# RWKV mixer behind its scan: gate layers and head norm merged into one block, the gate's mix moved to GpSimd beside the scan

## The edit

The token shift and the mix for the gate move from VectorE behind the scan to GpSimd inside it: four operations for one tile of 512 tokens in each of the steps 2 to 9, in a tile of their own, behind that step's staging copies. Steps 10 to 13 take half of the products of values and bonus with them. The gate's first weights are loaded during the scan into a scratch tile of the inverses, once these are done. The gate's two layers and the norm by heads become one block: TensorE does the gate's layers while VectorE and ScalarE do the sums and squares; the gain is multiplied in by GpSimd before the scaling and not behind it, into another tile; the addition of values times bonus moves from VectorE to GpSimd; and the split of the gated result into high and low part, which was the head of `dense`, is made in this block. The first weights of the output layer are loaded in it too.

```diff
-def token_shift(B, name, xx):
-    nc, ALU = B.nc, B.ALU
-    with nc.Block() as block:
-        @block.vector
-        def _(dve):
-            nc.vector.tensor_tensor(xx[:, :, 1:], B.xT[:, :, 0:SEQ - 1], B.xT[:, :, 1:], ALU.subtract)
-            nc.vector.tensor_scalar(xx[:, :, 0:1], B.xT[:, :, 0:1], -1.0, None, ALU.mult)
-def mix(B, which, xx, mixed):
-    nc, ALU = B.nc, B.ALU
-    with nc.Block() as block:
-        @block.vector
-        def _(dve):
-            for k in range(KD):
-                nc.vector.scalar_tensor_tensor(out=mixed[:, k], in0=xx[:, k], scalar=B.cols("rw_mu_2", which * KD + k, 1), in1=B.xT[:, k],
-                                               op0=ALU.mult, op1=ALU.add)
-def lora(B, name, mixed, w1, w2, rank, parts, middle, bias, last_func, out):
...
         rwkv_operands(B, AR, K, Bt, Vn, bonus, scale, l_dram, xt_dram, x_dram)
         B.recycle()
-        wkv(B, AR, K, Bt, Vn, scale, l_dram, xt_dram, x_dram)
+        mixed_g = sb(st, "mixed_g", [P, KD, SEQ])
+        tmp = sb(st, "wkv_tmp", [P, 2, 1024])
+        g_w1 = tmp[:].rearrange("p a n -> p (a n)")[:, 0:KD * 160].rearrange("p (k n) -> p k n", n=160)
+        wkv(B, AR, K, Bt, Vn, scale, l_dram, xt_dram, x_dram, bonus, mixed_g, tmp, g_w1)
         B.recycle()
-        xx, gate, y = K, At, R.rearrange("p u (c d) -> p u c d", d=HD)
-        token_shift(B, "rw_shift1", xx)
-        mix(B, 5, xx, Bt)
-        lora(B, "rw_g", Bt, "rw_g1_2", "rw_g2_2", 160, 2, ACT.Sigmoid, None, ACT.Copy, gate)
-        with ExitStack() as s2:
...
-            @block.gpsimd
-            def _(pool):
-                for u in range(KD):
-                    v = Vn[:, u].rearrange("p (c q) d -> p c q d", q=2)
-                    by_chunk = bonus[:, u].rearrange("p q c -> p c q").unsqueeze(3).broadcast_to([P, NCH // 2, 2, HD])
-                    nc.gpsimd.tensor_tensor(v, v, by_chunk, ALU.mult).then_inc(valued, 1)
-                pool.wait_ge(gain_loaded, 32)
-                for u in range(KD):
-                    pool.wait_ge(scaled, u + 1)
-                    nc.gpsimd.tensor_tensor(y[:, u], y[:, u], gain[:, u:u + 1].broadcast_to([P, NCH, HD]), ALU.mult).then_inc(gained, 1)
-            @block.vector
-            def _(dve):
-                chain = Chain(dve, chain_sem)
-                for u in range(KD):
-                    nc.vector.tensor_reduce(sums[:, 0, u], y[:, u], mybir.AxisListType.X, ALU.add).then_inc(summed, 1)
-                dve.wait_ge(summed, KD)
-                chain.link(nc.vector.tensor_scalar(sums[:, 0], sums[:, 0], 1.0 / HD, None, ALU.mult))
-                for u in range(KD):
-                    nc.vector.tensor_tensor(y[:, u], y[:, u], over_d(sums[:, 0, u]), ALU.subtract).then_inc(centred, 1)
-                    if u >= 1:
-                        dve.wait_ge(squared, u)
-                        nc.vector.tensor_reduce(sums[:, 1, u - 1], sq[:, (u - 1) % 2], mybir.AxisListType.X, ALU.add).then_inc(varied, 1)
-                dve.wait_ge(squared, KD)
-                nc.vector.tensor_reduce(sums[:, 1, KD - 1], sq[:, (KD - 1) % 2], mybir.AxisListType.X, ALU.add).then_inc(varied, 1)
-                dve.wait_ge(rooted, 1)
-                dve.wait_ge(centred, KD)
-                chain.link(nc.vector.reciprocal(rstd[:], rstd[:]))
-                def finish(u):
-                    dve.wait_ge(gained, u + 1)
-                    dve.wait_ge(valued, u + 1)
-                    nc.vector.tensor_tensor(y[:, u], y[:, u], Vn[:, u], ALU.add).then_inc(added, 1)
-                def take(u):
+        def out_loads(wt, i):
+            return [(wt[:, :, :], w_o[:, :, bass.ds(i * 256, 256)])]
+        ohi, olo = sb(st, "ohi", [P, KD, SEQ], F32R), sb(st, "olo", [P, KD, SEQ], F32R)
+        quarters = lambda T: T[:].rearrange("p k c -> p (k c)").rearrange("p (s k c) -> p s k c", s=2, c=256)
+        early = EarlyWeights(B, "rw_out", st, KD, 256, out_loads, tile=quarters(Bt)[:, 0])
+        rwkv_result(B, AR, K, Vn, bonus, mixed_g, g_w1, ohi, olo, early)
+        dense(B, "rw_out", KD // 2, 2, KD, P, P, out_loads, None, dve_body=add_deepnorm(B), xhi=ohi, xlo=olo, is_split=True, early=early,
+              slots=(quarters(K)[:, 0], quarters(K)[:, 1]))
+def rwkv_result(B, AR, K, Vn, bonus, mixed_g, g_w1, ohi, olo, early):
+    nc, A, ACT, ALU = B.nc, B.A, B.ACT, B.ALU
+    RP, PQ = 80, KD // 2
+    gate, y = AR[:, 0], AR[:, 1].rearrange("p u (c d) -> p u c d", d=HD)
+    yg = K[:].rearrange("p u (c d) -> p u c d", d=HD)
+    over_d = lambda T: T.unsqueeze(2).broadcast_to([P, NCH, HD])
+    with ExitStack() as st:
+        sb = lambda name, shape: st.enter_context(nc.sbuf_tensor("rwy_" + name, shape, F32))
+        sums, rstd, gain = sb("sums", [P, 2, KD, NCH]), sb("rstd", [P, KD, NCH]), sb("gain", [P, KD, HD])
+        sq = sb("sq", [P, 2, NCH, HD])
+        w2, hid = sb("w2", [RP, 2, D]), sb("hid", [RP, 2, SEQ])
+        ps = st.enter_context(nc.psum_tensor("rwy_ps", [P, 4, SEQ], F32))
+        psO = st.enter_context(nc.psum_tensor("rwy_psO", [P, 2, SEQ], F32))
+        psH = st.enter_context(nc.psum_tensor("rwy_psH", [RP, 2, SEQ], F32))
+        sem = lambda name: B.sem("rwy_" + name)
+        w2_loaded, gain_loaded, hidden, activated, produced, gate_taken = sem("w2_loaded"), sem("gain_loaded"), sem("hidden"), sem("activated"), sem("produced"), sem("gate_taken")
+        summed, centred, squared, varied, rooted, chain_sem = sem("summed"), sem("centred"), sem("squared"), sem("varied"), sem("rooted"), sem("chain")
+        valued, gained, scaled, added, turned, gated, hi_done = sem("valued"), sem("gained"), sem("scaled"), sem("added"), sem("turned"), sem("gated"), sem("hi_done")
+        block = st.enter_context(nc.Block())
+        @block.sync
+        def _(sp):
+            sp.dma_start(w2[:], A["rw_g2_2"][0].rearrange("(k p) n -> p k n", p=RP)).then_inc(w2_loaded, 16)
+            g = A["rw_lnx_g_2"][0].rearrange("(u e d) -> e u d", e=2, d=HD)
+            for e in range(2):
+                sp.dma_start(gain[e * HD:(e + 1) * HD], g[e:e + 1].broadcast_to([HD, KD, HD])).then_inc(gain_loaded, 16)
+            early.load(sp)
+        @block.tensor
+        def _(pe):
+            for m in range(2):
+                for k in range(KD):
+                    last = nc.tensor.matmul(psH[:, m], g_w1[:, k, m * RP:(m + 1) * RP], mixed_g[:, k], start=(k == 0), stop=(k == KD - 1))
+            last.then_inc(hidden, 1)
+            def produce(u):
+                if u >= 2:
+                    pe.wait_ge(gate_taken, u - 1)
+                for m in range(2):
+                    last = nc.tensor.matmul(psO[:, u % 2], w2[:, m, u * P:(u + 1) * P], hid[:, m], start=(m == 0), stop=(m == 1))
+                last.then_inc(produced, 1)
+            def turn(u):
+                pe.wait_ge(added, u + 1)
+                if u >= 4:
+                    pe.wait_ge(gated, u - 3)
+                for c in range(NCH):
+                    for e in range(2):
+                        h = slice(e * HD, (e + 1) * HD)
+                        last = nc.tensor.matmul(ps[h, u % 4, c * CH:(c + 1) * CH], y[:, u, c], B.ident[:, h], start=True, stop=True)
+                last.then_inc(turned, 1)
+            pe.wait_ge(w2_loaded, 16)
+            pe.wait_ge(activated, 1)
+            for u in range(KD + 4):
+                if u < KD:
+                    produce(u)
+                if u >= 4:
+                    turn(u - 4)
+        @block.scalar
+        def _(act):
+            def square(u):
+                act.wait_ge(centred, u + 1)
+                if u >= 2:
+                    act.wait_ge(varied, u - 1)
+                nc.scalar.activation(sq[:, u % 2], y[:, u], ACT.Square).then_inc(squared, 1)
+            for u in range(6):
+                square(u)
+            act.wait_ge(hidden, 1)
+            nc.scalar.activation(hid[:], psH[:], ACT.Sigmoid).then_inc(activated, 1)
+            for u in range(6, KD):
+                square(u)
+            act.wait_ge(varied, KD)
+            nc.scalar.activation(rstd[:], sums[:, 1], ACT.Sqrt, scale=1.0 / HD, bias=B.eps_gn[:, 0:1]).then_inc(rooted, 1)
+            def take_gate(u):
+                act.wait_ge(produced, u + 1)
+                nc.scalar.activation(gate[:, u], psO[:, u % 2], ACT.Copy).then_inc(gate_taken, 1)
+            for u in range(KD + 4):
+                if u < KD:
+                    take_gate(u)
+                if u >= 4:
+                    act.wait_ge(gated, u - 3)
+                    nc.scalar.activation(ohi[:, u - 4], gate[:, u - 4], ACT.Copy).then_inc(hi_done, 1)
+        @block.vector
+        def _(dve):
+            chain = Chain(dve, chain_sem)
+            for u in range(KD):
+                nc.vector.tensor_reduce(sums[:, 0, u], y[:, u], mybir.AxisListType.X, ALU.add).then_inc(summed, 1)
+            dve.wait_ge(summed, KD)
+            chain.link(nc.vector.tensor_scalar(sums[:, 0], sums[:, 0], 1.0 / HD, None, ALU.mult))
+            for u in range(KD):
```

(130 more changed lines are left out.)

1 line of the change is left out of this document (removed).

## The program it belongs to

```python
def rwkv7_time_mix(x, mu, w_rkv, w_o, ..., g1, g2, ..., r_k, lnx_g, lnx_b, v_first, value_mix):
    xx = jnp.pad(x, ((0, 0), (1, 0), (0, 0)))[:, :-1] - x
    xm = x[None] + xx[None] * mu[:, None, None, :]
    ...
    xv, xw, xa, xg = xm[2], xm[3], xm[4], xm[5]
    ...
    g = jax.nn.sigmoid(xg @ g1) @ g2                     # 1024 -> 160 -> 1024
    ...
    y = wkv7_scan(rh, decay, kh, vh, -kk, kk * ah)
    ym = jnp.mean(y, -1, keepdims=True)                  # over the 64 of a head
    yv = jnp.mean(jnp.square(y - ym), -1, keepdims=True)
    y = (y - ym) * lax.rsqrt(yv + RW_GN_EPS) * lnx_g.reshape(H, N) + lnx_b.reshape(H, N)
    y = y + jnp.sum(rh * kh * r_k, -1, keepdims=True) * vh
    out = (y.reshape(B, S, D).astype(x.dtype) * g) @ w_o
    return out, v_first
```

## The kernel as it stood

| what | us |
|---|---|
| median of 3 runs (lowest to highest) | 4028.33 (4026.57 to 4030.95) |
| the profiled execution | 4022.71, span 4020.9 |
| VectorE, ScalarE, GpSimd, TensorE busy, share of the span | 33%, 25%, 9%, 84% |
| scan, 3060 to 3120 us: TensorE busy of 60 us; GpSimd; VectorE | 56.8; 18.4; 22.7 |
| 3184 to 3250 us (last step and a half of the scan, then shift, mix and gate's layers): TensorE busy of 66 us | 42.5, granted clock 0.84 |
| 3250 to 3296 us (norm and turn, head of the output layer): VectorE busy of 46 us; TensorE; GpSimd | 43.2; 11.4; 22.3 |
| granted clock of TensorE in 3250 to 3296; 3296 to 3314; 3314 to 3360 | 0.68; 0.78; 1.00 |
| TensorE in the gate: first layer, second layer; the turns of the norm | 15.4, 14.0; 11.4 |
| VectorE: token shift, mix | 4.4, 5.4 |
| start of the norm's sums | at 3250.7 |
| split of the gated result at the head of `dense`, one tile: ScalarE; VectorE | 0.61; 0.68 |

### Its profile

One profiled execution on the slowest core, in us unless ns is written; L12 is line 12 of the kernel. 1 busy time (PEld: TensorE's weight loads), 2 busy tenths in 40 slices (PEclk: granted clock), 3 DMA queues, 4 the chain that ended last, 5 costly groups with the idle time before them and its releaser, 6 DMA issues. The chain is left out here.

```text
span 4020.9 us, 44366 instructions
## 1 busy us (share of the span) xinstructions
PE 3358.5 (84%) x17211; PEld 2133.2 (53%) x17211; DVE 1307.9 (33%) x2014; ACT 1008.5 (25%) x1698; POOL 367.7 (9%) x601
## 2 busy tenths in 40 slices
PE   7968889999896999999768777977979757978985
PEld 5735566878664787876523222334669734323322
DVE  3133334332545433224431000126955253101113
ACT  2213332221334222124321111113422222111111
POOL 1002220000300000000000000011213120000000
PEclk9869999999998999999889889988989978989997
DMA  7124433323311333232079999831121015999993
GB/s 184 32 81 167 163 95 84 93 82 86 94 39 50 89 93 95 68 105 74 32 298 391 393 392 393 308 123 40 53 72 23 20 45 218 387 392 392 386 392 124
DMA packets 442083, 668.39 MB, mean 166 GB/s; under 512 B 86676, under 2 KB 310849, under 8 KB 440649
## 3 DMA queue, kind: packets, MB, share of 16 engines
q1 hardware_dynamic: 415833, 600.40, 43.0%
q0 software_dynamic: 11936, 34.85, 2.9%
q10 hardware_dynamic: 14160, 30.94, 2.1%
HBM read 630.98 MB, written 35.13 MB: 166 GB/s over the span
## 5 line engine op out<-in xcount | busy, mean ns | idle before, releaser
L1828 PE MATMUL moe_ps<-moe_wgu,moe_xbT 128*64 128x512 f32 x2496 | 601.2, 638 | 124.0 <-DMA moe_wdn<-in_moe_w_down 122.8
L1828 PEld LDWEIGHTS moe_ps<-moe_wgu,moe_xbT 128*64 128x64 f32 x2496 | 189.8, 147 | 527.1 <-issue 525.6
L1839 PE MATMUL moe_ps<-moe_wdn,moe_hT 128*64 128x512 f32 x1248 | 285.0, 598 | 36.9 <-ACT moe_hT L1895 36.9
L181 PE MATMUL ffn_in_ps<-ffn_xhi,ffn_in_whi 128*128 128x512 f32 x704 | 280.6, 399 | 14.1 <-DVE ffn_xlo L323 14.1
L182 PE MATMUL ffn_in_ps<-ffn_xlo,ffn_in_whi 128*128 128x512 f32 x704 | 280.1, 398 | 0.0
L183 PE MATMUL ffn_in_ps<-ffn_xhi,ffn_in_wlo 128*128 128x512 f32 x704 | 279.9, 398 | 0.0
L2002 DVE TENSOR_TENSOR moe_gated_h<-moe_gated_h,moe_ps 128x256 f32<-128x256 f32 x78 | 32.8, 421 | 690.2 <-ACT moe_gated_h L1892 690.2
L1892 ACT ACT_TABLE_LOAD x78 | 100.1, 1283 | 469.0 <-issue 469.0
L1839 PEld LDWEIGHTS moe_ps<-moe_wdn,moe_hT 128*64 128x64 f32 x1248 | 82.7, 136 | 189.1 <-issue 133.6
L2006 DVE COPY moe_y<-moe_ps 128x512 f32<-128x512 f32 x78 | 53.9, 692 | 345.2 <-PE moe_ps L1839 345.2
L181 PEld LDWEIGHTS ffn_in_ps<-ffn_xhi,ffn_in_whi 128*128 128x128 f32 x704 | 133.3, 189 | 47.9 <-issue 15.6
(11 more groups left out here) (659 smaller groups left out, 6210.7 us busy)
## 6 DMA issues: line engine op xcount, KB each, us to landing
moe_wgu<-in_moe_w_gu SPq DMA_DIRECT2D x64, 4096.0 KB, 32.0
moe_wdn<-in_moe_w_down SPq DMA_DIRECT2D x64, 2048.0 KB, 31.9
ffn_came<-in_ffn_w_in SPq DMA_DIRECT2D x88, 512.0 KB, 5.0
na_modw<-in_ada_w SPq DMA_DIRECT2D x10, 4096.0 KB, 12.4
expert_rows<-moe_y ACTq DMA_DIRECT2D x156, 128.0 KB, 6.2
da_in_w<-in_attn_w_qkv SPq DMA_DIRECT2D x12, 1024.0 KB, 5.2
ro_w<-in_rw_w_rkv SPq DMA_DIRECT2D x24, 512.0 KB, 4.4
ffn_came<-in_ffn_w_out SPq DMA_DIRECT2D x8, 1408.0 KB, 7.2
```

The costliest lines, as they stand in the source:

```text
L181: nc.tensor.matmul(ps[0:width, slot * tiles + o], whi[:, slot, k, cols], xhi[:, k], start=(k == 0), stop=False)
L1828: last = nc.tensor.matmul(psGU[q * BLK:(q + 1) * BLK], xbT[:, k], cols[:, q], start=(k == 0), stop=(k == KD - 1))
L1839: last = nc.tensor.matmul(psY[q * BLK:(q + 1) * BLK], hT[:, k % 2, (k // 2) * BLK:(k // 2 + 1) * BLK], wdn[:, s, k, q * 512:(q + 1) * 512] ...
```

## On the chip

The edit saved 1.3% of the run time.

| | before | after |
|---|---|---|
| median, us (lowest to highest) | 4029.64 (4026.57 to 4031.64), 4 runs | 3972.63 (3971.78 to 3974.43), 4 runs |
| ratio, 95% interval | | 0.9867 [0.9854, 0.9881] |
| profiled execution, span | 4022.71, 4020.9 | 3971.78, 3970.0 |
| scan, first to last product with MrbT | 180.9 | 180.9 |
| scan's last product ends, to the output layer's first product | 100.7 | 47.5 |

Faster, by 57 us of medians and by about 54 us (48 to 59) by the ratio.

What follows compares the result with a forecast made beforehand. The prediction took VectorE's chain in the merged block as what is left: 56 us (55.4) instead of 101, 45 less; with 3 us charged to the scan, net 42 us less, so 3986 us, range 3974 to 4003.

Steps and rivals of the forecast that it cites:

- sums, centring, variance, reciprocal: VectorE's head norm in the merged block: 18 us before, taken as 26 us with GpSimd's gain beside and ScalarE's sigmoid between squares.
- scaling: VectorE's scaling of eight tiles in the merged block: 8 x 1.24 = 10 us, stretched to 12 by GpSimd's additions.
- gate and remainder, 8 tiles: VectorE's gating and remainder of the split in the merged block: 8 x (0.74 + 0.68) = 11.4 us.
- waits, block ends, first weight split: Rest of the merged block's time: 2 us of waits and 4 us of block ends and first weight split.
- charge to the scan: In the scan: GpSimd's new operations slow VectorE's inversion and masks, gate weights queue ahead of the inverses; 3 us lost.
- TensorE's list of 41 us: In the merged block: TensorE's two gate layers and turns take 41 us and fit within the 56 us.
- The way to the other side: In the scan: GpSimd overruns 8.6 us, twelve steps held up 4 us each, block waits eat the rest; about 4040 us; slower 0.03.

## Review

### Why the prediction was right about the gain and short on its size

**What was changed and what it brought.** The gate (shift, mix, weight load, two layers) stood between the scan and the head norm on the serial path, one engine working at a time. Running its layers beside the norm is the main cause of the gain. With the layers put back into a block of their own, and everything else kept, the kernel took 4001.5 us instead of 3972.6, and the stretch from the scan's last product to the output layer's first one grew from 47.5 to 76.2 us: 28.7 us, more than half of the 53.2 us that the change took off this stretch. With the shift and mix put back behind the scan it grew by 11.0 us, with the gate's first weights loaded there by 7.5 us. Undone one at a time, these three make 47.2 us. They need not add up, as each was undone with the other two in place. The other 6 us (the split inside the block, the output layer's first weights loaded early and the additions on GpSimd among them) were not taken apart by runs. The traces show 3.2 us of them between the start of the scaling and the first output product, 29.8 us before and 26.6 after, and 1.4 us in the gate's first layer, which took 15.4 us behind 21.0 us of idle TensorE and 13.9 us behind 1.5.

**The prediction took about 101 us for the stretch before and 56 after.** The first is right (100.7), the second was 47.5. By terms of what was to be left:

| term | predicted | measured |
|---|---|---|
| sums, centring, variance, reciprocal | 26 | 19.4 |
| scaling | 12 | 11.8 |
| gate and remainder, 8 tiles | 11.4 | 12.2 |
| waits, block ends, first weight split | 6 | 4.1 |
| charge to the scan | 3 | 0.0 |

**The failed step is the first term, over-sized by 6.6 us.** It took the 18 us of before and added 8 us for GpSimd's gain beside these operations and the sigmoid between two squares. From the sums to the start of the scaling the kernel before took 18.5 us and the changed one 19.4, 0.9 more. Two things were overlooked. First, those 18 us had GpSimd beside them already. The rows before, and then after:

```profile
3250.68 9.06 POOL L2606 TENSOR_TENSOR rw_Vn<-rw_Vn,rw_bonus 128x512 f32<-128x512 f32 x8 [70.74 <-POOLq L2075]
...
3255.88 2.94 DVE L2620 TENSOR_TENSOR rw_AR<-rw_AR,rw_y_sums 128x512 f32<-128x512 f32 x2
...
3260.81 0.68 DVE L2620 TENSOR_TENSOR rw_AR<-rw_AR,rw_y_sums 128x512 f32<-128x512 f32 x1
```

```profile
3209.48 12.12 POOL L2651 TENSOR_TENSOR rw_K<-rw_AR,rwy_gain 128x512 f32<-128x512 f32 x8 [3.81 <-DMA rwy_gain<-in_rw_lnx_g]
...
3213.50 1.16 DVE L2623 TENSOR_TENSOR rw_AR<-rw_AR,rwy_sums 128x512 f32<-128x512 f32 x1
```

GpSimd multiplied values and bonus for 9.1 us there, and two centrings took 2.94 us where an undisturbed one takes 0.68. In the new block half of these eight products are made in the scan, and the gain only starts behind its load, at 3209.48 us, beside five of the eight centrings: centring took 7.3 us before and 8.1 after. Second, ScalarE waited about 1 us for each centred tile, so the sigmoid and its table load fell mostly into its idle time: the next reduction waited 0.19 us. This held only while GpSimd slowed the centring: with GpSimd's gain and additions left out, the same reduction waited 1.8 us. What an operation costs an engine that idles between its others is not its duration.

**The scaling's 12 us came out (11.8), but in part by luck.** The prediction took 10 us as the scaling's own cost and 2 us for GpSimd beside it. The 1.24 us a tile that it started from already stood beside GpSimd's gain. With GpSimd's gain and additions left out, the eight tiles took 4.9 us, so GpSimd beside them costs about 7 us and the scaling itself 5.

**The charge to the scan was wrong in kind.** The prediction had 3 us for slower inverses and masks and for the gate's weights ahead of the inverses in the queue. The scan took 180.9 us in every kernel, with the mix in it or not. VectorE did get slower beside the mix, but only by 0.8 us: it was busy 50.3 us of the first 98.9 us of the scan before and 51.0 after. TensorE sets the step (busy 56.8 of 60 us in the scan of the kernel before), and GpSimd's mix of 4.4 us lies inside waits for TensorE: in the busiest kind of step, with VectorE inverting beside it, 2.5 us of wait were left.

**That TensorE's list of 41 us (two gate layers and the turns) fits was right for this kernel, but by less than it seemed.** The list measured 37.0 us, the turns 8.3 instead of 11.4 at a granted clock near 1.00. Its length was compared with VectorE's, not its order. With the gate's first weights loaded behind the scan, TensorE's first layer started 7.1 us later and VectorE waited 10.4 us, since ScalarE has the sigmoid ahead of two squares. With GpSimd's gain and additions left out, VectorE's own work got 9.6 us shorter and the stretch only 2.1 us, as VectorE then waited 7.4 us for turns that stand behind the gate's tiles in TensorE's order. So the block has two chains of nearly the same length. How short VectorE's alone would be stays open: with the gate's layers cut short TensorE fell to half its clock, and the stretch was 48.8 us.

**The way to the other side did not occur.** The prediction named about 4040 us, if the operations added to GpSimd overran the scan's steps. Its condition was four operations that need more than the 8.6 us a step that GpSimd waited; they took 4.4 us.

**The measured medians differ by 57 us, the stretch by 53.2.** The ratio's interval makes 48 to 59 us, and single executions of the kernel before lay between 4021 and 4033 us, so these runs show no cause beyond the stretch.

### What to carry to other kernels

Where two pieces of work on different engines stand in blocks of their own and neither needs the other, count the shorter one as free when they are merged, and then check order, not length: which queue has a wait of the one piece in front of an instruction of the other. Take the price of adding an operation to an engine from the idle gaps at its place, not from its duration, and see what contention the row that you start from already contains. When work is cut to find a bound, read the granted clock of the stretch first.

### What the runs showed of the hardware

Work on TensorE that looks like a cost can pay for itself through the clock. In the changed kernel TensorE runs the gate's first layer for 13.9 us behind the scan and the second at a granted clock of 1.00 (592 ns each). With the first layer cut to 1.9 us it idled 14 us, the second layer and the turns started at 0.50, 1.2 GHz, and one instruction took 1061 ns: half of the second layer took as long as the whole, and the stretch was 1.3 us longer with less work in it (one execution each). The kernels that keep the whole first layer show the same: its 32 products took 13.9 us behind 1.5 us of idle TensorE, 15.9 behind 8.6, 15.8 behind 12.3 and 15.4 behind 21.0. The Trainium skill, "TensorE: Matmul & The Clock Gate", § What's actually happening, says that the array's clock is set by how busy it has been and stands at 1.2 GHz behind idle time. The trace agrees: 0.50 behind 14 us of idle TensorE, 1.00 where the long first layer ran.

VectorE and GpSimd slow one another only on some operations. Beside GpSimd's gain the centring (two operands in SBUF) took 1.16 us (the first one 1.44) and 0.68 without it; the reductions (one operand) took 0.68 us with and without. The scaling took 0.61 us a tile alone (4.9 us for eight) and 1.48 beside the additions (11.8 for eight), while one addition then took 1.6 us, close to the 1.04 us of a GpSimd operation of this size in the scan plus 0.6 of VectorE's. In the scan, a product of two SBUF tiles in VectorE's inverses (128x144) took 0.73 us beside the mix and 0.31 without it, while the masks, with one operand in PSUM, took 0.41 in both. The Trainium skill, "GPSIMD Engine Reference", § 1. Specifications, states that GpSimd shares its SBUF interfaces with VectorE and that VectorE instructions with two SBUF inputs contend for them. The trace agrees, with 1.16 against 0.68 us for the centring; that one SBUF input is left alone is what the reductions show, 0.68 in both.
